# Halo keys and values computed in four quarters of the input dimension, between the first modulation slabs

**Profile.** How to read it: one execution, slowest core, us unless ns; L and a number is a source line. 1 busy time by engine, 2 the same in 40 slices (tenths; PEclk the granted TensorE clock), 3 DMA queues, 4 the chain that set the end, 5 groups by cost and what they waited for, 6 DMA issues and landing times.

```text
span 1744.4 us, 21395 instructions; the slowest of 8 cores (1738.2 to 1744.4 us)
## 1 busy us (share of the span) xinstructions
PE 1606.7 (92%) x8114; PEld 758.9 (44%) x8114; DVE 500.2 (29%) x853; ACT 352.8 (20%) x694; POOL 276.1 (16%) x251
## 2 busy tenths in 40 slices
PE   0447999998999999998999999999999999999996
PEld 0333444444445444444444444444444444444442
DVE  0331431188245532235110221110220011220047
ACT  1242551156332311124001000001001000000124
POOL 1000000000000001341000252000351000540046
PEclk9999999999999999999999999999999999999998
DMA  9999975776778678453697345534354341454423
GB/s 170 218 192 204 217 126 97 130 122 99 134 121 144 109 176 173 74 97 73 107 147 125 69 85 97 91 55 73 70 94 82 69 85 37 73 105 88 83 82 150
DMA packets 50999, 198.28 MB, mean 114 GB/s; under 512 B 3420, under 2 KB 3796, under 8 KB 47444
## 3 DMA queue, kind: packets, MB, share of 16 engines
q0 software_dynamic: 43568, 159.59, 53.7%
q1 hardware_dynamic: 7332, 37.33, 6.3%
HBM read 348.10 MB, written 8.39 MB: 204 GB/s over the span
## 4 chain that ended last, share of the span: by engine, by line
PE 86%; DMA 7%; DVE 4%; issue 2%; ACT 1%; SPq 0%; POOL 0%; DVEq 0%; POOLq 0%; ACTq 0%
PE psf L379 61%; PE psf L639 14%; PE psf L629 3%; DMA slab<-w_mod 2%; DMA glagb<-gla_norm_g 2%; DMA slab<-w_in 2%; PE psf L609 2%; PE psf L373 1%; PE psf L386 1%; PE psf L396 1%; DVE kf L1007 1%; DVE sp_u L992 0%; PE psf L393 0%; PE psf L412 0%; PE psf L439 0%
## 5 line engine op out<-in xcount | busy, mean ns | idle before, releaser
L379 PE MATMUL psf<-h2T,slab 128*128 128x512 bf16 x2688 | 582.0, 379 | 0.0
L379 PEld LDWEIGHTS psf<-h2T,slab 128*128 128x128 bf16 x2688 | 262.7, 98 | 319.2 <-issue 4.0
L1267 POOL TENSOR_TENSOR xres<-xres,etmp 128x512 f32<-128x512 f32 x160 | 211.8, 1328 | 242.8 <-DVE etmp L1107 242.8
L639 PE MATMUL psf<-slab,hT 128*128 128x512 bf16 x1152 | 249.1, 379 | 0.0
L379 PE MATMUL psf<-hxT,slab 128*128 128x512 bf16 x1024 | 225.2, 379 | 0.0
L879 ACT ACTIVATE sgate<-psf 128x512 bf16<-128x512 f32 x88 | 52.6, 598 | 779.9 <-PE psf L379 761.2
L1241 DVE TENSOR_TENSOR hT<-psf,sgate 128x512 bf16<-128x512 f32 x88 | 60.8, 691 | 481.3 <-PE psf L379 481.3
L1107 DVE TENSOR_TENSOR etmp<-psf,bc 128x512 f32<-128x512 f32 x160 | 110.0, 691 | 275.8 <-PE psf L639 174.0
L639 PEld LDWEIGHTS psf<-slab,hT 128*128 128x128 bf16 x1152 | 112.7, 98 | 135.9
L379 PEld LDWEIGHTS psf<-hxT,slab 128*128 128x128 bf16 x1024 | 99.3, 98 | 119.4 <-issue 4.3
L379 PE MATMUL psf<-slab,hxT 128*128 128x512 bf16 x512 | 118.4, 387 | 0.0
(11 more groups left out here) (187 smaller groups left out, 1000.6 us busy)
## 6 DMA issues: line engine op xcount, KB each, us to landing
slab<-w_mod POOLq DMA_DIRECT2D x24, 2048.0 KB, 17.7
slab<-w_ffn_gate POOLq DMA_DIRECT2D x11, 2048.0 KB, 15.1
slab<-w_ffn_up POOLq DMA_DIRECT2D x11, 2048.0 KB, 15.2
slab<-w_in POOLq DMA_DIRECT2D x9, 2048.0 KB, 27.6
slab<-w_ffn_down POOLq DMA_DIRECT2D x12, 1536.0 KB, 11.8
xt<-xs SPq DMA_DIRECT2D x16, 1024.0 KB, 11.9
slab<-w_conv POOLq DMA_DIRECT2D x8, 1536.0 KB, 20.8
xres<-xs SPq DMA_DIRECT2D x8, 1024.0 KB, 12.5
```

Of the source, the lines that this page charges most:

```text
L379: ins = pe.matmul(ps, lhsT=lhs(k), rhs=rhs(k), start=(k == 0), stop=(k == KC - 1))
L639: ins = pe.matmul(ps[:], lhsT=hT[:, c, t * 128:(t + 1) * 128], rhs=slab[:, c, :], start=(c == 0), stop=(c == nk - 1))
L1267: pool.tensor_tensor(out=x, in0=x, in1=etmp[added[0] % 2][:], op=ALU.add).then_inc(G.sem, G.tick("res", added[0]))
```

**Old kernel.**

- time, median of three runs: 1749.34 us
- the profiled execution's own span: 1744.4 us
- PE busy: 1606.7 us (92%)
- DVE, ACT, POOL busy: 500.2, 352.8, 276.1 us
- DMA queue q0 (slabs), share of 16 engines: 159.59 MB, 53.7%
- HBM read: 348.10 MB
- chain that ended last: PE, DMA, DVE, issue: 86%, 7%, 4%, 2%

**Reference program.**

```python
mx = silu(c) @ w_mod + b_mod              # modulation: six vectors of 2048; the same for c_ctx
hx = modulate(rmsnorm(x, norm1_g), sh1, sc1)
q, k, v, g, lf, lb, cb, cc, cx = split_proj(hx @ w_in)
la_f = log_sigmoid(lf @ w_gate_f + b_gate_f) / 16      # la_b in the same way
# bidirectional gated linear attention: S_t = diag(a_t) S_{t-1} + k_t^T v_t ; o_t = q_t S_t
mix = concat(rmsnorm(o) * gla_g * silu(g), cb * conv3(cc * cx)) @ w_out
x = x + gt1 * mix
h2 = modulate(rmsnorm(x, norm2_g), sh2, sc2)
x = x + gt2 * ((silu(h2 @ wg) * (h2 @ wu)) @ wd)
return rmsnorm(x, final_g)
```

**Modification.** The k and v columns of `w_in` are laid out on the host as four slabs, each with 512 of the 2048 input rows and all 1536 columns. Each is a job behind two of the eight modulation slabs. A halo job n has 24 groups of four matmuls (three column blocks s, eight tiles j) over rows 512n to 512n+511. Its results are added in f32 to partial sums that lie in `vtm_h` and in the not yet used `hxT`; the last job writes the bf16 outputs. The later modulation slabs move behind k, v, g and the convolution chunks. The halo tiles get four input buffers, `hxT` gets the tile as its outer dimension, and all eight own tiles are normed and transposed in the last halo job. A modulation slab's buffer is free after its 16 matmuls.

```diff
-    for n in FIRST:
-        mod(n)
-    for n in range(3):
-        jobs.append(("halo", n, win[1 + n], KC, 512))
-        mod(16 + n)
+    for q in range(4):
+        mod(FIRST[2 * q])
+        mod(FIRST[2 * q + 1])
+        jobs.append(("halo", q, t["w_kv"][q], 4, COLS))
     jobs.append(("q", 0, win[0], KC, 512))
-    mod(19)
     jobs.append(("k", 0, win[1], KC, 512))
-    mod(12)
-    for kind, c0, mods in (("v", 2, (13, 14)), ("g", 4, (15, 8))):
+    mod(16)
+    for kind, c0, mods in (("v", 2, (17, 18)), ("g", 4, (19, 12))):
         for s in range(2):
             jobs.append((kind, s, win[c0 + s], KC, 512))
             mod(mods[s])
+    rest = [13, 14, 15, 8, 9, 10, 11]
     for ch in range(8):
         jobs.append(("conv", ch, t["w_conv"][ch], KC, 384))
-        if ch < 3:
-            mod(9 + ch)
+        if rest:
+            mod(rest.pop(0))
...
-        for j in range(NH):
-            g = n * NH + j
-            steps.append(("group", j))
-            if g % 2 == 0 and g // 2 < NT:
-                steps.append(("norm", NH + g // 2))
-            if g % 2 == 1 and 0 <= (g - 3) // 2 < NT:
-                steps.append(("turn", NH + (g - 3) // 2))
-            if g in (10, 18):
-                steps.append(("shift", (g - 10) // 8))
-            if 9 <= g <= 16:
-                steps.append(("far", g - 9))
-            if 8 <= g <= 15:
-                steps.append(("gate", g - 8))
-            if g == 22:
-                steps.append(("state", "f"))
+        if n == 0:
+            steps += [("norm", 2), ("norm", 3), ("turn", 2), ("turn", 3), ("shift", 0)]
+            for j in range(4):
+                steps += [("group", (0, j)), ("norm", 4 + j), ("group", (1, j)), ("group", (2, j)), ("turn", 4 + j)]
+            steps.append(("shift", 1))
+            steps += [("group", (s, j)) for j in range(4, NH) for s in range(3)]
+        elif n < 3:
+            steps += [("shift", 0), ("shift", 1)] + [("group", (s, j)) for j in range(NH) for s in range(3)]
+        else:
+            steps += [("shift", 0), ("shift", 1), ("low", 0), ("low", 1)]
+            for u in range(NH):
+                steps.append(("gate", u))
+                if u == 0:
+                    steps.append(("group", (0, NEAR[0])))
+                if u < NH - 1:
+                    steps.append(("group", (0, NEAR[u + 1])))
+                steps += [("group", (1, NEAR[u])), ("group", (2, NEAR[u])), ("norm", NH + u)]
+                if u:
+                    steps.append(("turn", NH + u - 1))
+                steps.append(("far", u))
+            steps += [("state", "f"), ("turn", NH + NT - 1), ("own", 0), ("own", 1)]
...
-    xt = [palloc(f"xt{i}", [128, D], F32, 81920 + i * 8192) for i in range(2)]
+    xt = [palloc(f"xt{i}", [128, D], F32, 81920 + i * 8192) for i in range(4)]
...
-    hxT = palloc("hxT", [128, KC, T], BF16, 0)
+    hxT = palloc("hxT", [128, NT, KC, 128], BF16, 0)
...
+    def own_half(k, half):
+
+        return hxT[:, 4 * half:4 * half + 4, k, :]
+
+    def wide(ps):
+
+        return ps.rearrange("p (t i) -> p t i", i=128)
+
+    def so_far(s, j):
+
+        if s == 0:
+            return vtm_h[:, j, :].bitcast(F32)
+        return hxT[:, NEAR.index(j), 8 * (s - 1):8 * s, :].rearrange("p k i -> p (k i)").bitcast(F32)
+
+    def halo_out(s, j):
+
+        return ktm_h[:, j, :] if s == 0 else vtm_h[:, j, (s - 1) * 512:s * 512]
+
+    def by_act(n, s, j):
+
+        return n == 0 and (s + j) % 2 == 0
...
                         if what == "group":
-                            ps = bank(kind, n, at)
-                            sixteen(ps[:], (kind, n, at), lambda k: hxh[:, k, at * 128:(at + 1) * 128], lambda k: slab[:, k, :])
+                            s, j = at
+                            ps = bank(kind, n, s, j)
+                            for k in range(4):
+                                ins = pe.matmul(ps[:], lhsT=hxh[:, 4 * n + k, j * 128:(j + 1) * 128], rhs=slab[:, k, s * 512:(s + 1) * 512], start=(k == 0), stop=(k == 3))
+                            ins.then_inc(P.sem, P.tick(kind, n, s, j))
                             P.known[("job", i)] = P.n
+                        elif what == "shift":
+                            pe.wait_ge(*((A.sem, A.at("hs", n)) if at else (V.sem, V.at("hs", n))))
+                        elif what == "low":
...
-                    for j in range(8):
+                    for j in (0, 2, 4, 6, 1, 3, 5, 7):
                         c, half = j // 2, j % 2
+                        if kind == "q" and j == 1:
+                            pe.wait_ge(A.sem, A.at("os"))
+                            low_rank(0, 1)
                         ps = bank(kind, n, j)
-                        sixteen(ps[:], (kind, n, j), lambda k: slab[:, k, c * 128:(c + 1) * 128], lambda k: hxT[:, k, half * 512:(half + 1) * 512])
+                        sixteen(wide(ps[:]), (kind, n, j), lambda k: slab[:, k, c * 128:(c + 1) * 128], lambda k: own_half(k, half))
...
-                if kind not in ("halo", "v", "g", "conv"):
+                if kind not in ("mod", "halo", "v", "g", "conv"):
...
                 act.wait_ge(P.sem, P.at("x", x, 0))
+                if x >= NH:
+                    act.wait_ge(V.sem, V.at("halo", 3, 2, NEAR[x - NH]))
                 act.activation(out=turned(x, 0), in_=B.of("x", x, 0)[:].bitcast(BF16).rearrange("p (j i) -> p j i", j=8), func=AF.Copy).then_inc(A.sem, A.tick("x", x, "col"))
...
+                        if what == "group" and by_act(n, *at):
+                            copy((kind, n, *at), so_far(*at), B.of(kind, n, *at)[:])
...
+            def halo_part(n, s, j):
+                dve.wait_ge(P.sem, P.at("halo", n, s, j))
+                ps = B.of("halo", n, s, j)[:]
+                if n == 0:
+                    dve.tensor_copy(out=so_far(s, j), in_=ps).then_inc(V.sem, V.tick("halo", n, s, j))
+                else:
+                    if by_act(n - 1, s, j):
+                        dve.wait_ge(A.sem, A.at("halo", n - 1, s, j))
+                    else:
+                        dve.wait_ge(V.sem, V.at("halo", n - 1, s, j))
+                    if n == 3 and s == 1:
+                        dve.wait_ge(V.sem, V.at("halo", 3, 0, j))
+                    dve.tensor_tensor(out=so_far(s, j) if n < 3 else halo_out(s, j), in0=ps, in1=so_far(s, j), op=ALU.add).then_inc(V.sem, V.tick("halo", n, s, j))
+                B.give(V, "halo", n, s, j)
...
                         elif what == "shift" and at == 0:
+                            dve.wait_ge(A.sem, A.at("x", 3, "col"))
+                            dve.wait_ge(V.sem, V.at("x", 3, "col"))
+                            shift_scale(lambda k: hxh[:, k, 0:512], range(4 * n, 4 * n + 4), 2)
+                            V.known[("hs", n)] = V.n
+                        elif what == "low" and at == 1:
+                            copy(("l", 1, 1), laug[0:32, T + 512:2 * T], B.of("l", 1, 1)[0:32, :])
+                        elif what == "own" and at == 0:
                             dve.wait_ge(A.sem, A.at("x", NH + 3, "col"))
                             dve.wait_ge(V.sem, V.at("x", NH + 3, "col"))
-                            shift_scale(hxT, 0, range(KC), 0)
+                            shift_scale(lambda k: own_half(k, 0), range(KC), 0)
                             V.known[("os",)] = V.n
                         elif what == "far":
...
             def load_xt(x):
-                if x >= 2:
-                    sp.wait_ge(V.sem, V.at("x", x - 2, "xn"))
-                sp.dma_start(out=xt[x % 2][:], in_=xs[(x + 8) % 16]).then_inc(xt_in[x % 2], 16)
+                if x >= 4:
+                    sp.wait_ge(V.sem, V.at("x", x - 4 if x < NH + 2 else x - 2, "xn"))
+                buf = xt_turn(x)[0]
+                sp.dma_start(out=xt[buf][:], in_=xs[(x + 8) % 16]).then_inc(xt_in[buf], 16)
 
             def load_gate_bias(v):
                 sp.dma_start(out=bc[:], in_=bmod[v].partition_broadcast(128)).then_inc(gate_bias_in, 16)
 
             for dst, src in ((rows_c[:], c2_d), (consts[:], consts_d), (rows_g[:], ng_d), (rows_w[:], cw_d)):
                 sp.dma_start(out=dst, in_=src).then_inc(small, 16)
-            for x in range(2):
-                load_xt(x)
             for dst, src in ((pick[:], pick_d), (bmT[:].rearrange("p n j -> p (n j)"), bmodT), (flags[:], flags_d), (mask[:], mask_d), (sel[:], sel_d),
                              (glagb[:], glag_d.partition_broadcast(128))):
                 sp.dma_start(out=dst, in_=src).then_inc(small2, 16)
-            for x in range(2, NH + NT):
+            for x in range(NH + NT):
                 if x == NH:
-                    sp.wait_ge(V.sem, V.at("modT", FIRST[6]))
+                    sp.wait_ge(P.sem, P.at("mod", FIRST[7]))
                 load_xt(x)
...
+        "w_kv": np.ascontiguousarray(w_in[:, 512:2048].reshape(4, 4, 128, COLS)),
```

More of the change, by code:

```diff
@@ L64 @@
 FIRST = [4, 0, 5, 1, 6, 2, 7, 3]
+COLS = 1536
 NEAR = [3, 4, 2, 5, 1, 6, 0, 7]
```

(104 more changed lines are left out.)

**After the run.** The kernel now needs 2.0% more time.

The kernel takes 1784.68 us (median of four runs, 1782.43 to 1788.22) against 1748.92 us before: slower, by a ratio of 1.0203 (95% interval 1.0191 to 1.0215), some 36 us. The profiled execution has a span of 1786.6 us; its slowest core is core 2, where it was core 1 before.

A forecast was written before the change was run, and what follows sets the result against it. DMA was taken to bound the first 155.5 us, TensorE the stretch to q. Q starting 21 us earlier, less 5 us for moved slabs and 1 us in the convolution, left 15 us gained: 1734 us, range 1722 to 1749.

The forecast's parts named there:

- 1 us in the convolution: Convolution: the charge subtracted there, next to 5 us of slabs moved later, from q's 21 us earlier start.
- the last halo job starts near 180 us: Start: last quarter's start, 24 us later than the first halo job's before, from about 175 us of loading plus 5 us.
- 52 MB at 3.4 us per MB: Start: eight modulation slabs, four halo slabs and eight tiles must load before the last quarter, about 175 us.
- the 5 us for buffers that come free late: Start: added to the loading time, above all for the first quarter, which waits for its tiles.
- 63 us of work: Last quarter to q: 123.0 us less 62 us of halo matmuls and 5 us of slabs, plus 7 us low rank.
- 10 of stalls: Last halo job: 10 us allowed for stalls before q.
- 4 for the own tiles' modulation: Before q: 4 us for the modulation of the own tiles, which q waits for.
- 17 us of additional VectorE work: Last halo job: eight scalings of 1286 ns and 24 additions of about 690 ns, some 17 us more.
- the halo's low rank, put at 7 us: Last quarter to q: low rank for the halo comes into this stretch, adding 7 us.
- The strongest way to a slower kernel: Last halo job: 110 us if own tiles take 13 us each; q near 290, total about 1766 us; slower: 0.10.
- q was to begin 21 us earlier: End of the first part: q starts at about 257 us instead of 278.5 us.
- The slabs moved later: After q begins: three modulation slabs return later, costing 5 us, plus 1 us in the convolution.

**Why the prediction was wrong.**

**Main cause: the modulation slabs that moved into the convolution.** The prediction, 1734 us against 1784.68 measured, let three later modulation slabs move back, with "1 us in the convolution" beside their 5 us on TensorE. In fact seven instead of three stand behind its eight chunks, and the convolution grew from 194.2 to 227.2 us. The kernel before, with its slabs put in these places and nothing else changed, lost 22 us (ratio 1.0125), and its convolution took 224.2 us; the changed kernel with two of the seven put back, one ahead of q and one ahead of k, got 22 us back (1.0203 to 1.008).

The failed step is to price a slab in the convolution by TensorE alone. Its last chunks are also where residual tiles are loaded (the own tiles again, 1 MB each, for the additions behind the output projection); six of the eight are issued from 647.6 to 650.4 us. From 632.8 us, where the last two pairs of modulation slab and chunk begin to be issued, to 700.3 us, where the last chunk's slab lands, 14 MB of slabs and 6 MB of tiles came in 67.5 us, 3.4 us per MB, as in the start. A pair of 7 MB is then 24 us of DMA for 22.5 us of TensorE work, and the six tiles are 20 us more. In the kernel before the same tiles are loaded with the DMA share at 0.99 and 1.03, while TensorE is busy throughout (core 2 of the kernel before):

```profile
635.00:655.00 20.00, 20.00 (x95) 9.05 (x93) 5.74 (x8) 2.64 (x4) 0.74 (x1) 1.00 0.99 267
655.00:675.00 20.00, 20.00 (x94) 9.04 (x93) 5.75 (x8) 2.64 (x4) 0.74 (x1) 1.00 1.03 184
```

After the change two waits of 16.1 us in all follow. The 33 us about add up: two slabs more among the first chunks cost 7.7 us (201.9 against 194.2 us with five instead of three), two more are 3.8 us of TensorE, the waits are 16.1 on the profiled core, and the matmuls at half rate behind them some 5. That it takes both the slabs and the tiles is the likely reading, not a shown one. The tiles without slabs behind these chunks bring no wait (in the kernel before, and with two slabs put back), and five pairs ahead of the tiles had none either; but these were 25 to 30 us apart, as matmuls of the attention scans ran between them. By an estimate from the 3.4 us per MB, the last chunk's slab would have landed near 680 us without the tiles, about when TensorE would have been ready for it had the first wait and its slow matmuls not cost 12 us. No kernel left the tiles out or moved them.

The Trainium skill says in "DMA: Bandwidth & Descriptors", under "Issuing engines are not separate DMA queues", that transfers started from different engines run on the same 16 DMA engines and interleave. The trace agrees: the last convolution slab, issued by POOL at 659.4 us, took 40.9 us to land while six residual tiles of SyncE came in, where the five such slabs ahead of the tiles had taken 20.9 to 23.5 us.

**The failed step in the first part: "the last halo job starts near 180 us".** It started at 205 us (median of the cores). The volume, 52 MB at 3.4 us per MB, was right as a lower bound of 175 us; the 5 us for buffers that come free late should have been 30. There are three slab buffers, and the first quarter and the two modulation slabs behind it filled them. No slab was issued between 43.2 and 112.7 us (profiled core), until the first quarter was done, and each later quarter's slab, too, waited for the quarter before it, whose buffer it takes, and then for 14 to 18 us of loading. The first quarter lasted 43 us, twice its matmuls, as four tiles go through square, scaling and transposition one behind the other, 6 to 7 us each. So the queues stood idle for 26 of the 120 us from 80 to 200 us. With those steps reordered the last quarter began at 197.6 us and the time fell by some 6 us. With the two slabs out of the convolution as well it was 199.3 us, against 201.1 without the reordering: a gain of 7 us in one comparison and of 2 in the other. The first quarter's slab in a buffer of its own brought nothing that is clear of noise: the last quarter began 4 us earlier with it in one comparison and 4 us later in the other. What is left of the 25 us missed, about 18 after the reordering, wasn't taken apart further.

**What held.** From the start of the last quarter to q the prediction had 77 us: 63 us of work, 10 of stalls and 4 for the own tiles' modulation. It names 17 us of additional VectorE work as well, but its sum doesn't contain them; the additions did cost 692 ns each, as assumed, and ran beside the matmuls. On the profiled core the stretch was 209.9 to 285.2, 75 us, with TensorE busy for 63.8 us and idle for 11.5, of which 6.3 were for the modulation. Inside the work the agreement is partly luck: the halo's low rank, put at 7 us, took 9.9, the first ten of its 32 matmuls in 4.43 us at the lower clock, for which the sum had no term. The strongest way to a slower kernel was put into just this part (110 us, by tiles at 13 us each), and it wasn't there: one tile's load of 10.4 us stood in the chain and left TensorE idle for 2.6 us.

**The sum.** q was to begin 21 us earlier and begins 2.5 us later, 23.5 us missed. The slabs moved later were to cost 6 us, of which 1 in the convolution; from q on it is 33 us in the convolution and 2 ahead of it, 29 us missed. Together that is 52 us by medians over the cores, and 1784.68 less 1734 is 51 us. Even with both causes eased, five slabs in the convolution and the first quarter's steps reordered, the kernel stays at 1.0055 of the one before: the range's upper end, 1749 us, wasn't reached by any of these kernels. The wider error was to price DMA only where the change worked on it, and to treat the later stage, into which it put 16 MB more, as one where TensorE alone counts.

**What to carry to other kernels.**

When slabs are moved in a stream of loads, add up the megabytes against TensorE's time in each stage they move into, together with what other queues load there. In the convolution that sum was 24 us of DMA against 22.5 us of matmuls for a pair of slabs, and 20 us of residual tiles on top. A DMA share near 1.0 with TensorE at 100% is a stage that has nothing to give. A round of buffers turns a slow first user into idle queues: look at how long each job holds its buffer, not only at its matmul time, and at which job's buffer a load takes. Where the jobs' pattern has as many members as there are buffers, the long job always waits for the long job before it. And in engines that take their steps in one order, put the next tile's head ahead of the last tile's tail.

**What the runs showed of the hardware.**

TensorE's clock cost time in the stage with waits. In 120 to 140 us of the changed kernel the granted clock was 0.64, after a wait for the slab, and the chain shows 49 matmuls of 512 columns in 13.25 us behind that wait (270 ns each), and the next 45 in 9.89 us (220 ns). The first twelve, from 129.5 to 134.6 us, stand 0.43 us apart, which is the lower level, 1.2 GHz; later they stand 0.216 us apart, 2.4 GHz. Each of the middle quarters so took 23 us instead of 20.7. The Trainium skill, "TensorE: Matmul & The Clock Gate", under "HAM oscillation — how this bites in real kernels", describes matmuls that start cold after every DMA wait; the trace agrees.

The end of the convolution shows the same: behind a wait of 9.1 us for a slab the 16 matmuls of the first group took 6.54 us in the changed kernel's timeline, where a group takes 3.45 us without a wait.

```profile
667.89 6.54 PE L402 MATMUL psf<-hxT,slab 128*128 128x512 bf16 x16 [9.06 <-DMA slab<-w_conv]
```
